# Gate products spread over the attention stage of a hybrid decoder layer, with their sigmoids taken through tanh and kept where the residual lies

## What was changed

- The products of ga and gb, 32 a chunk, move from the gate stage into the conv stage as segments of their own (`G`), between c1 and B of their block; those of the last block and group come at its end. `order_conv` then deals out 62 segments where it had 32 (in the last chunk fewer), over the same steps. The gate stage keeps the products of ya and yb.
- The sigmoid is taken as 0.5 tanh(x/2) + 0.5 in two ScalarE instructions, the first in place in PSUM, the second into SBUF. Before, it was one Sigmoid instruction.
- The sigmoids of a whole chunk are kept in bf16 in the six tiles `x1` that hold the residual from the tail stage on. So the residual is loaded during the gate stage, tile by tile as the sigmoids in it are used up, and for later chunks no longer after the store of y.
- The weights `wmg` (4096 elements a partition) are split in two loads of 2048: `wga` in the conv stage, `wgb` in the gate stage.
- The output transposes oT come behind the first segment of their step, not behind the last one.
- The division of the attention is one piece on VectorE; before, its last multiplication stood between the addition and the maximum of a later unit.

```diff
+def gate_bank(ci, j, gi, t):
+    return t if (ci, j, gi) == (LAST, 0, 0) else 2 + 4 * t
+def branch_bank(j, gi):
+    return 2 * ((j * 2 + gi) % 4)
+def x_tiles(j):
+    return [tt for tt in range(6) if tt * 2048 < (j + 1) * 1536 and j * 1536 < (tt + 1) * 2048]
+def last_gate(tt):
+    return [j for j in range(8) if tt in x_tiles(j)][-1]
...
             segs.append([("c1", j, gi)] + ([late] if late else []))
-            segs.append([("B", j, gi)])
+            segs += [[("G", j, gi, 1)], [("G", j, gi, 0)], [("B", j, gi)]]
             late = ("U", j, gi)
     adas = [("adaT", u) for u in range(4, 8)] + [("adaG", u) for u in range(2)] if ci == 0 else []
     out = []
     if ci == LAST:
-        out += segs.pop(0) + [("sT",)] + segs.pop(0) + [("sPV",)]
+        c1, gb, ga, b = [segs.pop(0) for i in range(4)]
+        g2 = [segs.pop(i) for i in (1, 1)]
+        out += ga + gb + c1 + [("sT",)] + b + g2[0] + g2[1] + [("sPV",)]
+    held_back = [segs.pop(-3), segs.pop(-2)]
     nstep = len(att) + 3
     nseg = len(segs)
     done = 0
@@ -142,16 +165,16 @@
         want = ((k + 1) * nseg) // nstep
         here = segs[done:want]
         done = want
-        for seg in here:
+        for i, seg in enumerate(here):
             out += seg
+            if i == 0 and 2 <= k < nstep - 1 and att[k - 2][1] == 1 and att[k - 2][0] > 0:
+                out.append(("oT", att[k - 2][0] - 1))
         if 2 <= k < nstep - 1:
-            qb, hk = att[k - 2]
-            if hk == 1 and qb > 0:
-                out.append(("oT", qb - 1))
-            out.append(("PV", qb, hk))
-        if adas and here and here[-1][0][0] == "B" and here[-1][0][2] == 1:
+            out.append(("PV",) + att[k - 2])
+        if adas and any(seg[0][0] == "B" and seg[0][2] == 1 for seg in here):
             out.append(adas.pop(0))
     out.append(late)
+    out += held_back[0] + held_back[1]
...
                 out.append(("wcv", ci, item[1]))
+                out.append(("wga", ci, item[1]))
             if item[0] in ("adaT", "adaG"):
                 out.append(item)
         for j in range(8):
-            out.append(("wmg", ci, j))
+            out.append(("wgb", ci, j))
...
-        x1 = [sb("x1_%d" % i, [128, D], F32) for i in range(6)]
+        xres = sb("xres", [128, 6 * D], F32)
+        x1 = [xres[:, i * D:(i + 1) * D] for i in range(6)]
+        sgs = xres.bitcast(BF16)
...
-        sga = [sg[:, i * 512:(i + 1) * 512] for i in range(2)]
-        sgb = [sg[:, 1024 + i * 512:1536 + i * 512] for i in range(2)]
...
+        def gate(j, t, g0, n):
+            return sgs[:, j * 1536 + t * 768 + g0:j * 1536 + t * 768 + g0 + n]
...
+                    elif item[0] == "G":
+                        j, gi, t = item[1:]
+                        g0, n, kind = groups[gi]
+                        k = weights(("wga", ci, j))
+                        wv = wview(k, 2048, "p (k t n) -> p k t n", k=8, t=2)
+                        b = gate_bank(ci, j, gi, t)
+                        take(b)
+                        proj8(b, n, lambda kb: wv[:, kb, t, :], lambda kb: hT[:, kb, g0:g0 + n]).then_inc(
+                            S["pe_g"], tick("pe_g", ci, j, gi, t))
+                        unload(("wga", ci, j), "pe_g")
+                        held[b] = [("act_sg", (ci, j, gi, t))]
...
-                    k = weights(("wmg", ci, j))
-                    wv = wview(k, 4096, "p (k t n) -> p k t n", k=8, t=4)
+                    k = weights(("wgb", ci, j))
+                    wv = wview(k, 2048, "p (k t n) -> p k t n", k=8, t=2)
                     for gi, (g0, n, kind) in enumerate(groups):
-                        b0 = 4 * gi
-                        for t in range(4):
-                            take(b0 + t)
-                            if t == 0 or t == 1:
-                                ins = proj8(b0 + t, n, lambda kc: wv[:, kc, t, :], lambda kc: hT[:, kc, g0:g0 + n])
-                            elif t == 2:
-                                if j == 0:
-                                    e.wait_ge(S["dve_cv"], at("dve_cv", ci, 7, gi))
-                                ins = proj8(b0 + t, n, lambda kc: wv[:, kc, 2, :], lambda kc: AR[:, 16 + kc, g0:g0 + n])
-                            else:
-                                if j == 0:
-                                    if kind == "p":
-                                        e.wait_ge(S["act_oT"], at("act_oT", ci, group_tiles(ci, gi)[-1]))
-                                    else:
-                                        e.wait_ge(S["dve_so"], at("dve_so"))
-                                        e.wait_ge(S["act_so"], at("act_so"))
-                                ins = proj8(b0 + t, n, lambda kc: wv[:, kc, 3, :], lambda kc: AR[:, 8 + kc, g0:g0 + n])
-                            ins.then_inc(S["pe_g"], tick("pe_g", ci, j, gi, t))
-                            held[b0 + t] = [("act_sg", (ci, j, gi, t)) if t < 2 else ("dve_t", (ci, j, gi, t - 2))]
-                    unload(("wmg", ci, j), "pe_g")
+                        b = branch_bank(j, gi)
+                        take(b)
+                        if j == 0:
+                            e.wait_ge(S["dve_cv"], at("dve_cv", ci, 7, gi))
+                        proj8(b, n, lambda kc: wv[:, kc, 0, :], lambda kc: AR[:, 16 + kc, g0:g0 + n]).then_inc(
+                            S["pe_g"], tick("pe_g", ci, j, gi, 2))
+                        held[b] = [("dve_t", (ci, j, gi, 0))]
+                        take(b + 1)
+                        if j == 0 and kind == "p":
+                            e.wait_ge(S["act_oT"], at("act_oT", ci, group_tiles(ci, gi)[-1]))
+                        elif j == 0:
+                            e.wait_ge(S["dve_so"], at("dve_so"))
+                            e.wait_ge(S["act_so"], at("act_so"))
+                        proj8(b + 1, n, lambda kc: wv[:, kc, 1, :], lambda kc: AR[:, 8 + kc, g0:g0 + n]).then_inc(
+                            S["pe_g"], tick("pe_g", ci, j, gi, 3))
+                        held[b + 1] = [("dve_t", (ci, j, gi, 1))]
+                    unload(("wgb", ci, j), "pe_g")
...
-            def gate_stage(ci):
-                for j in range(8):
-                    for gi, (g0, n, kind) in enumerate(CHUNKS[ci]["groups"]):
-                        ss = (j * 2 + gi) % 2
-                        for t in range(2):
-                            e.wait_ge(S["pe_g"], at("pe_g", ci, j, gi, t))
-                            if j == 0:
-                                e.wait_ge(S["pe_PT"], at("pe_PT", ci, *attention_units(ci)[-1]))
-                            if j > 0:
-                                e.wait_ge(S["dve_t"], at("dve_t", ci, j - 1, gi, t))
-                            e.activation(out=(sga, sgb)[t][ss][:, 0:n], in_=ps[:, 4 * gi + t, 0:n], func=AF.Sigmoid).then_inc(
-                                S["act_sg"], tick("act_sg", ci, j, gi, t))
+                    elif item[0] == "G":
+                        j, gi, t = item[1:]
+                        g0, n, kind = groups[gi]
+                        acc = ps[:, gate_bank(ci, j, gi, t), 0:n]
+                        e.wait_ge(S["pe_g"], at("pe_g", ci, j, gi, t))
+                        e.activation(out=acc, in_=acc, func=AF.Tanh, scale=0.5).then_inc(S["act_th"], tick("act_th", ci, j, gi, t))
+                        if ci > 0:
+                            for tt in x_tiles(j):
+                                e.wait_ge(S["d_y%d" % tt], at("d_y%d" % tt, ci - 1, tt))
+                        e.wait_ge(S["act_th"], at("act_th", ci, j, gi, t))
+                        e.activation(out=gate(j, t, g0, n), in_=acc, func=AF.Identity, scale=0.5, bias=0.5).then_inc(
+                            S["act_sg"], tick("act_sg", ci, j, gi, t))
...
-                if divide:
-                    divided(ci, *divide)
...
-            def divided(ci, qb, hk):
-                sl = hk % 2
-                po = ps[:, 5, 0:260].rearrange("p (h d) -> p h d", d=65)
                 e.wait_ge(S["dve_rc"], at("dve_rc", ci, qb, hk))
...
-                        if item[1:] in attention_units(ci)[-3:]:
-                            divided(ci, *item[1:])
-                        else:
-                            divide = item[1:]
...
-                            e.tensor_tensor(out=(t1s, t2s)[t][ss][:, 0:n], in0=ps[:, 4 * gi + 2 + t, 0:n],
-                                            in1=(sga, sgb)[t][ss][:, 0:n], op=ALU.mult).then_inc(S["dve_t"], tick("dve_t", ci, j, gi, t))
+                            e.tensor_tensor(out=(t1s, t2s)[t][ss][:, 0:n], in0=ps[:, branch_bank(j, gi) + t, 0:n],
+                                            in1=gate(j, t, g0, n), op=ALU.mult).then_inc(S["dve_t"], tick("dve_t", ci, j, gi, t))
...
+            def load_residual(ci):
+                for tt in range(ntiles(ci)):
+                    e.wait_ge(S["dve_t"], at("dve_t", ci, last_gate(tt), 1, 1))
+                    load_x(ci, tt, "mix")
...
-                for tt in range(ntiles(ci + 1)):
```

(42 more changed lines are left out.)

## The computation

```python
h = _rmsnorm(x, norm1_g) * (1.0 + sc1) + sh1
proj = h @ w_in
b_gate, c_gate, xa, q, k, v, ga, gb = jnp.split(proj, cuts, axis=-1)
u = c_gate * xa
uc, new_conv = _causal_conv(u, conv_buf, conv_w)       # width 3
ya = (b_gate * uc) @ w_conv_out
o, k_state, v_state = attend(q, k, v, sinks)           # window 128, 16 heads of 64, 4 kv heads
#   p = exp(s - m); p = p / (sum(p) + exp(sink - m)); o = p @ v
yb = o @ w_attn_out
mixed = jax.nn.sigmoid(ga) * ya + jax.nn.sigmoid(gb) * yb
x = x + g1 * (mixed @ w_mix_out)
h2 = _rmsnorm(x, norm2_g) * (1.0 + sc2) + sh2
a, val = jnp.split(h2 @ w_up, 2, axis=-1)              # D_FF = 2816
ac, new_ffn = _causal_conv(a, ffn_buf, ffn_conv_w)
x = x + g2 * ((jax.nn.gelu(ac, approximate=False) * val) @ w_down)
```

## Baseline

| | |
|---|---|
| time, median of 3 (lowest to highest) | 1415.01 us (1414.66 to 1415.75) |
| profiled execution: its time, its span on the slowest core | 1416.99 us, 1415.5 us |
| spans of the 8 cores | 1400.7 to 1415.5 us |
| mean granted TensorE clock of the 8 cores | 0.969 to 0.978 |
| TensorE busy | 1248.0 us (88%) |
| VectorE, ScalarE, GpSimd busy | 756.7 us (53%), 653.6 us (46%), 115.4 us (8%) |
| chain that ended last, by engine | PE 50%, DVE 16%, issue 13%, ACT 10%, DMA 9% |

### Its profile

How to read it: one execution, slowest core, us unless ns; L and a number is a source line. 1 busy time by engine, 2 the same in 40 slices (tenths; PEclk the granted TensorE clock), 3 DMA queues, 4 the chain that set the end, 5 groups by cost and what they waited for, 6 DMA issues and landing times.

```text
span 1415.5 us, 28213 instructions; the slowest of 8 cores (1400.7 to 1415.5 us)
## 1 busy us (share of the span) xinstructions
PE 1248.0 (88%) x8860; PEld 720.0 (51%) x8997; DVE 756.7 (53%) x1594; ACT 653.6 (46%) x1489; POOL 115.4 (8%) x297
## 2 busy tenths in 40 slices
PE   1687889898999999888999899999879989979996
PEld 1354555554555545555556465544555555435442
DVE  1355773226566445788422666644548832646644
ACT  3434663116545544576411754452436732455522
POOL 1010110000000000011000010000101100101000
PEclk9998999999999999999999999999979999989999
DMA  9757466864798568531375455455994247557563
GB/s 178 147 115 125 75 106 118 134 112 77 120 149 150 110 130 177 151 71 34 81 139 97 90 92 100 79 118 100 182 212 69 53 81 136 90 111 118 97 115 106
DMA packets 38464, 160.86 MB, mean 114 GB/s; under 512 B 8048, under 2 KB 11120, under 8 KB 30192
## 3 DMA queue, kind: packets, MB, share of 16 engines
q0 software_dynamic: 29648, 127.97, 53.8%
q1 hardware_dynamic: 8672, 31.07, 7.2%
HBM read 277.03 MB, written 13.89 MB: 206 GB/s over the span
## 4 chain that ended last, share of the span: by engine, by line
PE 50%; DVE 16%; issue 13%; ACT 10%; DMA 9%; DVEq 1%; ACTq 0%; POOL 0%; POOLq 0%; SPq 0%
PE ps L452 34%; PE ps L813 9%; DVE B_sb L1508 5%; DVE C_sb L1503 5%; ACT ge L1081 4%; DMA arena<-ckT 2%; PE ps L642 2%; DMA ring<-wadaT_t 2%; DMA ring<-wq_t 1%; DMA ring<-wmg_t 1%; ACT sg L974 1%; ACT hT L879 1%; DVE mx L1353 1%; PE ps L721 1%; PE ps L630 1%
## 5 line engine op out<-in xcount | busy, mean ns | idle before, releaser
L452 PE MATMUL ps<-hT,ring 128*128 128x512 bf16 (+2 forms) x4456 | 744.5, 323 | 56.9 <-DVE arena L1515 12.4
L452 PEld LDWEIGHTS ps<-hT,ring 128*128 128x128 bf16 x4544 | 412.9, 99 | 368.0 <-issue 110.3
L813 PE MATMUL ps<-ring,arena 128*128 128x512 bf16 x729 | 164.6, 382 | 5.0 <-DMA ring<-wdn_t 2.9
L1081 ACT ACTIVATE ge<-B_sb 128x512 bf16<-128x512 bf16 (+2 forms) x132 | 66.7, 505 | 169.0 <-DVE B_sb L1508 169.0
L1460 DVE TENSOR_TENSOR C_sb<-ps,sg 128x512 bf16<-128x512 f32 (+2 forms) x96 | 51.5, 536 | 169.0 <-PE ps L452 167.3
L1046 ACT ACTIVATE sg<-ps 128x512 bf16<-128x512 f32 (+2 forms) x96 | 45.1, 473 | 193.0 <-PE ps L452 143.3
L452 PE MATMUL ps<-arena,ring 128*128 128x512 bf16 (+2 forms) x766 | 125.7, 317 | 0.1
L1515 DVE TENSOR_TENSOR arena<-ps,ge 128x512 bf16<-128x512 f32 (+2 forms) x132 | 70.8, 536 | 100.7 <-ACT ge L1081 97.4
L813 PEld LDWEIGHTS ps<-ring,arena 128*128 128x128 bf16 x748 | 72.8, 98 | 91.2 <-issue 8.1
L974 ACT ACTIVATE sg<-xl,mneg 128x256 bf16<-128x256 f32 (+1 forms) x256 | 106.7, 490 | 3.2 <-POOL mneg L1643 3.2
L452 PEld LDWEIGHTS ps<-arena,ring 128*128 128x128 bf16 x768 | 70.1, 98 | 48.2
(11 more groups left out here) (141 smaller groups left out, 1099.6 us busy)
## 6 DMA issues: line engine op xcount, KB each, us to landing
ring<-wup_t POOLq DMA_DIRECT2D x66, 512.0 KB, 7.2
ring<-wmg_t POOLq DMA_DIRECT2D x24, 1024.0 KB, 10.3
ring<-wcv_t POOLq DMA_DIRECT2D x24, 768.0 KB, 9.1
ring<-wdn_t POOLq DMA_DIRECT2D x12, 1024.0 KB, 8.5
x<-xin SPq DMA_DIRECT2D x17, 512.0 KB, 13.5
y<-x SPq DMA_DIRECT2D x17, 512.0 KB, 6.7
ring<-wadaT_t POOLq DMA_DIRECT2D x8, 1024.0 KB, 16.4
ring<-wq_t POOLq DMA_DIRECT2D x6, 1024.0 KB, 10.9
```

The lines of the kernel that those rows point to most:

```text
L452: ins = e.matmul(ps[:, b, 0:n], lhsT=lhs(kc), rhs=rhs(kc), start=(kc == 0), stop=(kc == 7))
L813: ins = e.matmul(ps[:, tt, 0:512], lhsT=AR[:, jf, tt * 128:(tt + 1) * 128], rhs=wv[:, jf - a, :], start=(jf == 0), stop=(jf == NJF - 1))
L1081: e.activation(out=ge[buf][:, 0:n], in_=B_sb[buf][:, 0:n], func=AF.Gelu).then_inc(S["act_ge"], tick("act_ge", ci, jf, gi))
```

## On the chip

Slower: a run takes 3.5% more time than it did.

| | before | after |
|---|---|---|
| time, median | 1415.12 us | 1465.21 us |
| lowest to highest of 4 | 1414.66 to 1415.75 us | 1460.24 to 1466.84 us |
| profiled execution: time, span of the slowest core | 1416.99 us, 1415.5 us | 1460.24 us, 1458.7 us |
| mean granted TensorE clock of the 8 cores | 0.969 to 0.978 | 0.957 to 0.964 |

The kernel became slower: the ratio is 1.0348, with a 95% interval of 1.0321 to 1.0374.

The account below looks back on a forecast made before the run. TensorE was taken to bound the kernel except in the conv stages, where it idles 44 us. From 1415 us, minus 22 us idle time and 5 us clock, plus 2 us later loads, gives 1390 us, range 1371 to 1407.

Parts of the forecast that it names:

- the 2 us: First chunk and around the mix products: later weight and residual loads were to cost 2 us.
- the stretch that the prediction counted its idle time in: First chunk's conv stage: TensorE busy for 88.1 of 104 us, so idle for 15.9 us, of 44 us in all.
- 5 us back from a fuller TensorE: Conv stages, partly at a lower clock (0.94 to 0.98): a fuller TensorE should regain some 5 us in clock.
- the prediction's terms: Second chunk's conv stage: 17.5 us of TensorE idle time before, with 0.3 us left in each of 27 steps.
- 0.3 us of idle time a step: Conv stages, 27, 27 and 19 steps: 0.3 us idle left per step, so 22 of 44 us stay.
- the weak point: ScalarE in the conv stage: 32 two-instruction gates add 30 us, 111 of some 145 us; banks free only after the second.
- the rival: Conv stages: ScalarE holds TensorE's banks, 0.75 us idle in each of 73 steps, 55 us, ending at 1426 us; slower: 0.12.

## Review

### Why the prediction was wrong

It forecast 1390 us (1371 to 1407), faster; measured were 1465.21 us, slower.

**The main cause.** Six loads of modulation weights in the first chunk (`wadaT` and `wadaG`, 1 MB each) lost their lead. All weights pass through a ring of 12288 elements a partition, and a load is issued only when TensorE is done with the loads whose place it takes. The conv stage works off blocks of weights. Since half of the gate weights moved into it, a block takes 5120 elements of the ring in place of 3072, and the ring's plan then laid each of the six loads, of 4096 elements each, over weights of the block used just before it. Three of them could be issued only when the last segment before their own use was done (a segment is a group of products of that stage), the other three one segment earlier; before the change at least a whole block had lain between. TensorE waited 59.0 us for DMA in that stage, against 9.5 us before, at a granted clock of 0.85, against 0.95. With the order and the places of the first chunk's loads alone altered, the time fell by 60 us, to 1405.24 us. With the six loads held back in the kernel before, and nothing else altered, it rose by 82 us, to 1497.63 us.

**The step that failed.** The prediction moved the products and said that "2 us go to later weight and residual loads in the first chunk and around the mix products". That term measured 60 us: some 50 us of waits for DMA and the lower clock that came with them. The prediction gives no working for the 2 us. Bandwidth would not have contradicted it: DMA was busy for 0.61 of that stage before and only 0.45 after. What it left out is when a load may be issued, which the ring plan fixes and which can be read from the code: for each load, what it covers, and when that is last used. The trace of before had a sign of it: the first conv stage runs from 88 to 229 us, and just before the stretch that the prediction counted its idle time in (122 to 226 us) TensorE stood 9.5 us for a load of `wcv`.

**The clock.** The prediction expected 5 us back from a fuller TensorE. In the second chunk the granted clock of the conv stage did go from 0.96 to 1.00, though it also reached 0.99 with the two small parts of the change alone (output transposes earlier, division in one piece) and no gate moved. In the first chunk the waits for DMA cost about 13 us more of TensorE's busy time (165.75 us against 152.71 us with the loads laid out anew), so there the term had the wrong sign. The timeline shows it: after an idle stretch of 11.17 us eight transposes took 1.01 us, where they had taken 0.61 us. The Trainium skill, "TensorE: Matmul & The Clock Gate", section "HAM oscillation — how this bites in real kernels", describes waits for DMA that throw the engine to its lower clock, so that the next products start cold; by that rule, this case's trace agrees, with 0.85 in the stage with the waits and 0.99 without them.

**What was right.** Moving gate products into a conv stage that has idle TensorE time shortens the two stages where the loads have a lead. In the second chunk conv and gate stage together went from 208.3 to 196.4 us, by 11.9 us; the prediction's terms make 17.5 - 8.1 = 9.4 us there, and some clock. But half of it, 6.0 us, the two small parts bring by themselves (202.3 us); the gates' move is worth the other 5.9 us. About 0.3 us of idle time a step were expected to stay; of the stage's 154 us TensorE idled 10.8 us over 27 steps, 0.4 us. With the loads mended the whole kernel takes 1405.24 us, inside the range, yet only 10 us under the kernel before, where 25 us were forecast.

**What was too hopeful.** Of these 10 us, 9 us come from the two small parts (1406.57 us by themselves). The 1 us between that run and the one with the loads mended is within the noise of the two: moving the gates brought nothing that can be told from zero. The stages show where its gain went. Against the run with the small parts alone, the conv and gate stages of the three chunks took 9.9 us less, 5.9 us less and 2.1 us more, some 14 us less in all. But the tail stage of the first chunk took 5.3 us more (151.1 us; there TensorE waits 3.6 us for `wmix`, behind the new layout), the down stage of the second chunk 4.2 us more (64.6 us), and some other stages up to 1.3 us more each. What holds the gain down, as far as the runs show it:

- The second ScalarE instruction of a gate costs 14 us (1390.95 us with one instruction in place of two, the affine half left out). The prediction named it as the weak point and gave it no term.
- In the third chunk the two stages together gained nothing (183.6 us before, 187.2 us after): there TensorE waits 6.8 us for the first load of gate weights, which lies over `wk` and so again could be issued only late, and 8.9 us for the gates' last instruction.
- In the down stage of the second chunk ScalarE waited 10.0 us for the loads of the next chunk's x, against 5.0 us before, and TensorE 5.7 us for ScalarE's result, against none. There the ring plan is another too: the third piece of `wdn` covers the first, so that it is issued only when the first is used up, together with the fourth and 2 us before the x loads, which took 13.1 us to land in place of 6.3 us. That this is the reason was only argued and not tried apart.
- In the first conv stage the kernel with the new layout still waits 9.0 us for `wga`.

The second and the third item were seen in the kernel after; the kernel with the new layout has them too (7.5 us for that load, and 11.3 and 6.7 us in that down stage). So next to nothing is what the move brought with that layout, not what it can bring.

**What the rival got.** The way to the slower side that the prediction named was ScalarE holding TensorE's banks. In the first conv stage that was 8.0 us of waits, with or without the late loads, and 25.4 us in the whole kernel. Taking the second instruction away brought 14 us, spread over the three conv stages. The cost is real, but it is not what made the kernel slower than before: with it in place and the loads mended the kernel was 10 us faster than before.

### What to carry to other kernels

Where weights go through a ring, a load's size and place in the list are part of the schedule: before a product is moved, write down for each load what it covers, when that is last used, and how much work lies between that and its own first use. If that work is shorter than the time a load takes to land, the rest is a wait, whatever the mean bandwidth says. Here a load of 1 MB took 8.3 us from issue to landing with nothing else in flight, and those of `wadaT` in the kernel after took 13.4 us in the median. Loads of another rhythm than the main one (here six of 4096 elements among blocks of 5120) are best given a place of their own, which here turned 59 us of waits into 9 us without moving a byte more, for 4 us in the stage behind.

### What the runs showed of the hardware that was not expected

- A wait for DMA cost more than itself. In the first conv stage 50 us less of waiting brought 62 us, for TensorE's own busy time fell by 13 us at a granted clock of 0.99 in place of 0.85.
- A load of 1 MB of bf16 that is issued when all queues are idle (`wadaT`, 134.1 us) held TensorE until 144.9 us, 10.8 us after its issue, with three other loads issued within 1.7 us behind it. In the run with the late loads in the kernel before, the wait for one unit was 12.3 us on average.
- Alone, a load was faster. In the trace of the kernel before, GpSimd's loads (f32 cast to bf16 on the way) with no other load of the core in flight landed 5.1, 6.8 and 8.3 us after their issue (medians for 512 KB `wup`, 768 KB `wcv` and 1 MB `wmix`; sizes in bf16).
- Tanh and exponentials took turns without a table load between them. In the kernel after the first tanh of each chunk has one, 3 in all, and the exponentials none; before, the first sigmoid of each chunk had one. Both traces have 14 in all, 1.28 us each. The Trainium skill, "ScalarE: Activation LUTs", section "Table sets: the hidden batching unit", has tanh in the set of exp; by that, this case's trace agrees.
